# A forget gate's sigmoid computed as 1/(1 + exp(-z)) on two engines, in an RG-LRU and HGRN2 block on eight cores

### What is the reference?

```python
u = rmsnorm(h, pre_norm_w)                                  # 1024 x 1024
p = einsum('bsd,de->bse', u, w_in)                          # 1024 x 6144
lru_x, lru_gate, q, f_raw, v, hgrn_gate = split(p)
...
lb = lower_bounds
f = lb + (1.0 - lb) * sigmoid(f_raw)                        # 8 heads of 128 channels
o = hgrn2_chunked(silu(q), heads(1.0 - f), v, log(f))       # recurrence per head
y_hgrn = rmsnorm(o, gnorm_w) * silu(hgrn_gate)
y = concatenate([y_lru, y_hgrn]) @ w_out                    # 1024 x 1024
h = h + rmsnorm(y, post_norm_w)
```

### What was edited?

The forget gate's sigmoid is replaced by exp(-z) on ScalarE, and an addition of one and a reciprocal on VectorE, in place in `K`. ScalarE's exponential and logarithm share a function table, which the loop over the heads now keeps, except in head 3, where the sigmoid of another gate still needs its own.

```diff
                 def forget_gate(h):
                     act.wait_ge(f_scaled, h + 1)
-                    A(K[:], K[:], ACT.Sigmoid).then_inc(f_sigmoid_ready, 1)
+                    A(K[:], K[:], ACT.Exp, scale=-1.0).then_inc(f_exp_ready, 1)
...
                 for h in range(NH):
-                    table(SIGMOID)
+                    table(LOG_EXP)
                     if h:
                         keys_by_token(h - 1)
                     forget_gate(h)
                     if h == 3:
+                        table(SIGMOID)
                         gate_sigmoid(1)
-                    table(LOG_EXP)
+                        table(LOG_EXP)
                     log_f(h)
...
+                def sigmoid_of(h):
+                    dve.wait_ge(f_exp_ready, h + 1)
+                    TS(K[:], K[:], 1.0, None, ALU.add).then_inc(f_one_added, 1)
+                    dve.wait_ge(f_one_added, h + 1)
+                    V_.reciprocal(K[:], K[:]).then_inc(f_sigmoid_ready, 1)
...
                     if h == 3:
                         gate_product(1)
+                    sigmoid_of(h)
                     suffix_sums(h)
                     keys(h)
                     decayed_keys(h)
```

More of the change, by code:

```diff
@@ L262, in build @@
         values_ready, f_scaled, f_sigmoid_ready = sems("values_ready f_scaled f_sigmoid_ready")
+        f_exp_ready, f_one_added = sems("f_exp_ready f_one_added")
         first_half_done, last_history_done = sems("first_half_done last_history_done")
```

### What does the profiler show before the change?

How to read it: one execution, slowest core, us unless ns; L and a number is a source line. 1 busy time by engine, 2 the same in 40 slices (tenths; PEclk the granted TensorE clock), 3 DMA queues, 4 the chain that set the end, 5 groups by cost and what they waited for, 6 DMA issues and landing times.

```text
span 406.9 us, 4721 instructions; the slowest of 8 cores (406.1 to 406.9 us)
## 1 busy us (share of the span) xinstructions
PE 399.6 (98%) x1918; PEld 335.1 (82%) x1918; DVE 237.5 (58%) x260; ACT 253.3 (62%) x247; POOL 57.8 (14%) x100
## 2 busy tenths in 40 slices
PE   8999999999999999999999999999999999999994
PEld 7888888888888888888888888888888888889883
DVE  2798986498696338546254242561433639488942
ACT  4895758676995388794185672970976307348521
POOL 1012871020020001000511201101110100000000
PEclk9999999999999999999999999999999999999999
DMA  7973949559549676645779998599697419838401
GB/s 196 324 261 82 238 89 208 122 89 289 136 83 213 159 155 136 136 90 104 207 142 226 238 213 230 131 215 229 151 215 184 77 27 269 242 112 219 92 0 52
DMA packets 11685, 66.94 MB, mean 165 GB/s; under 512 B 1680, under 2 KB 2192, under 8 KB 5392
## 3 DMA queue, kind: packets, MB, share of 16 engines
q0 software_dynamic: 7488, 50.33, 54.4%
q1 hardware_dynamic: 4032, 16.30, 13.8%
q10 hardware_dynamic: 144, 0.00, 0.0%
HBM read 66.11 MB, written 0.52 MB: 164 GB/s over the span
## 4 chain that ended last, share of the span: by engine, by line
PE 96%; DMA 2%; DVE 0%; ACT 0%; SPq 0%; DVEq 0%; issue 0%
PE prod L1402 35%; PE prod L1414 21%; PE mix L1468 11%; PE mix L1414 8%; PE prod L1596 5%; PE prod L1354 5%; PE mix L1354 3%; DMA R<-xT 2%; PE mix L1493 2%; PE prod L1493 2%; PE mix L1484 2%; PE mix L1506 1%; PE mix L1477 1%; PE mix L1580 0%; PE mix L1571 0%; PE mix L1579 0%
## 5 line engine op out<-in xcount | busy, mean ns | idle before, releaser
L1402 PE MATMUL prod<-xh,hi 128*128 128x512 f32 x208 | 81.5, 392 | 0.0
L1402 PE MATMUL prod<-xh,lo 128*128 128x512 f32 x208 | 81.0, 390 | 0.0
L1402 PE MATMUL prod<-xl,hi 128*128 128x512 f32 x208 | 81.0, 389 | 0.0
L595 ACT ACTIVATE lo<-hi 128x2048 fp32r<-128x2048 f32 x22 | 41.5, 1904 | 22.1 <-DMA hi<-pairs 22.1
L1414 PE MATMUL prod<-hi,xh 128*128 128x512 f32 x128 | 50.2, 392 | 0.0
L1414 PE MATMUL prod<-lo,xh 128*128 128x512 f32 x128 | 49.9, 390 | 0.0
L1414 PE MATMUL prod<-hi,xl 128*128 128x512 f32 x128 | 49.8, 389 | 0.0
L1402 PEld LDWEIGHTS prod<-xh,lo 128*128 128x128 f32 x208 | 39.0, 188 | 8.2
L1402 PEld LDWEIGHTS prod<-xl,hi 128*128 128x128 f32 x208 | 39.1, 188 | 8.0
L1402 PEld LDWEIGHTS prod<-xh,hi 128*128 128x128 f32 x208 | 39.1, 188 | 7.9
L580 ACT ACT_TABLE_LOAD x27 | 34.6, 1283 | 1.7 <-PEq L1688 1.3
(11 more groups left out here) (247 smaller groups left out, 743.8 us busy)
## 6 DMA issues: line engine op xcount, KB each, us to landing
hi<-pairs POOLq DMA_DIRECT2D x22, 1024.0 KB, 7.6
lo<-pairs POOLq DMA_DIRECT2D x22, 1024.0 KB, 10.1
WO<-w_out SPq DMA_DIRECT2D x3, 2048.0 KB, 10.1
gwh<-gates POOLq DMA_DIRECT2D x4, 512.0 KB, 8.3
gwl<-gates POOLq DMA_DIRECT2D x4, 512.0 KB, 5.9
WO<-w_out SPq DMA_DIRECT2D x2, 1024.0 KB, 8.0
XC<-xT SPq DMA_DIRECT2D x3, 512.0 KB, 13.4
R<-xT SPq DMA_DIRECT2D x4, 256.0 KB, 6.4
```

The lines of the kernel that those rows point to most:

```text
L595: A(lo[i][:], hi[i][:], ACT.Copy, scale=-1.0).then_inc(minus_high, 1)
L1402: ins = M(product(g)[:, half * HALF:(half + 1) * HALF], w[:, i % 2, k], u[:, half, k], start=(first and k == 0), stop=(last and k == KD - 1))
```

### How fast was the old version?

| | before |
|---|---|
| median of 3 runs | 408.89 us (408.24 to 430.45) |
| profiled execution | 408.64 us |
| its span, slowest core | 406.9 us (all cores 406.1 to 406.9) |
| TensorE (PE) busy | 399.6 us, 98% |
| VectorE (DVE) busy | 237.5 us, 58% |
| ScalarE (ACT) busy | 253.3 us, 62% |
| ACT table loads | 27, 34.6 us, 1283 ns each |
| chain that ended last | PE 96%, DMA 2% |
| granted TensorE clock | 0.995 to 0.999 on all cores |

### What was expected?

TensorE, busy 98% of the span, was taken to bound the kernel; each chain grows by 5.3 us (head 3: 8.3), and the excess over slack sums to 16.4 us of waits, plus about 1 us for weights: 426 us, range 410 to 441.

### What happened to the run time?

Change in run time: +7.0%.

| | before | after |
|---|---|---|
| median of 5 runs each | 408.7 us | 437.29 us |
| ratio | 1 | 1.0702 (95% interval 1.0688 to 1.0715) |
| span of the profiled execution, slowest core | 406.9 us | 435.4 us |
| VectorE busy | 237.5 us | 295.4 us |
| ScalarE busy | 253.3 us | 238.0 us |

The change made the kernel 28.6 us (7%) slower. The page of the kernel after: busy time, TensorE and its clock in 40 slices, and the chain that ended last.

The account below looks back on a forecast made before the run.

Parts of the forecast that it names:

- a reciprocal of eight cycles per column: Other case for VectorE's reciprocal: it takes 8 to 9 us, five heads pay 3 us more each, near 441 us.
- the chain from the forget product to the decayed keys has 2 to 4 us of slack in five heads: Slack before TensorE's transposes: 2.1 us in head 0, 2.8 in head 3, 3.8 in head 5, 2.2 in heads 6 and 7.
- The saved table loads are worth nothing by themselves: On ScalarE, about 14 saved loads buy nothing by themselves; one 1.28 us load per head leaves the chain.
- The reciprocal at 5.6 us, from 8 columns: VectorE's reciprocal of 1,024 columns costs 4.7 us more than the 0.85 us addition, about 5.6 us.
- the 37 ns: Reciprocal of 8 columns, 203 ns, beside 166 for a tensor-scalar; the difference read as 4.6 ns per column.
- The waits for keys at 16.4 us: TensorE waits for decayed keys in heads 0, 3, 5, 6 and 7: 3.2, 5.5, 1.5, 3.1 and 3.1 us.
- the gate's share of the chain, put at 3 us: Head 3's chain now also holds the gate's table load, sigmoid and product, about 3 us that ran beside it.
- what stands between the waits, put at 1 us: Beyond the waits for keys, about 1 us for weights whose negated copies come later on ScalarE.
- The strongest other side: Reciprocal about 1.1 us, chain grows 0.8 us, inside slack except head 3; kernel stays 409 to 410 us; within 2% 0.17.

### Why was the prediction right on side and cause, and 11 us short?

The forecast was 426 us, range 410 to 441, slower with chance 0.81; the kernel took 437.29 us beside 408.7.

The 11 us missing are 3.1 us of waits for keys and 8 us of what stands between these waits. The upper end of the range was drawn for another case, a reciprocal of eight cycles per column, 8 to 9 us, that costs five heads 3 us more each. That case did not come true, the reciprocal took 6.55 us; that 437.29 lies inside the range owes something to luck.

**The main cause: one VectorE reciprocal of 6.55 us per head, on the chain that TensorE waits for.** With a multiplication in its place, everything else of the change kept, the kernel took 410.33 us: the reciprocal is 27.0 of the 28.6 us. With half of its columns it took 417.6 us.

**TensorE bounds the kernel before, and the chain from the forget product to the decayed keys has 2 to 4 us of slack in five heads: right.** TensorE waited in exactly heads 0, 3, 5, 6 and 7, and in none of 1, 2 and 4. That before it waited for nothing there did not mean the chain had room for 6 us more.

**The saved table loads are worth nothing by themselves: right.** ScalarE made 12 loads fewer (15.4 us of busy time), and the kernel without the reciprocal took 410.33 us, not less than before. The forecast still took 1.28 us per head off the chain. A load did leave the place between ScalarE's first step and the logarithm, but that needed no saving: with 14 loads put back behind the exponential, beside the reciprocal, the time was 438.13 us, 0.8 us more, since ScalarE stood idle there.

**The reciprocal at 5.6 us, from 8 columns: right in kind, 0.95 us short.** The prediction read the 37 ns by which an 8-column reciprocal exceeds an 8-column tensor-scalar as time per column, 4.6 ns on top of the addition's. Measured were 6554 ns for 1,024 columns and 3353 for 512, that is 6.25 ns per column, where the addition took 694 ns for 1,024. The 8-column row itself (203 ns) fits that line, 0.15 us fixed and 8 columns at 6.25 ns; what misled was to take the fixed parts of the two instructions as equal, where an estimate from 166 ns for 8 columns and 694 for 1,024 gives the tensor-scalar 10 ns more. The Trainium skill, "VectorE: DVE Perf Modes", section "First, the fixed hardware budget", says that a reciprocal runs an iterative divide with a repeat count of 8 in VectorE's pipe. The trace agrees that each column costs several times an addition's; a factor of exactly 8 does not show, 6554 to 694 ns being 9.4 and including fixed parts.

**The waits for keys at 16.4 us: 19.5 measured.** Forecast were 3.2, 5.5, 1.5, 3.1 and 3.1 us for heads 0, 3, 5, 6 and 7; measured 4.75, 5.64, 2.14, 5.00 and 1.99. The longer reciprocal adds 0.95 us to each head's chain and the shorter addition (0.69 us, not 0.85) takes 0.15 back. In head 3 little of that shows, as the gate's share of the chain, put at 3 us, was about 2.5: the chain grew by 18.8 - 10.2 = 8.6 us where 8.3 were forecast. The sum also treated ScalarE's first step as fixed behind the product, and it is not: in head 0 the exponential began 2.7 us behind the scaling's start and not 1.8, as a table load now stands before it, and in head 6 3.1 us, as two weights' negated copies and the copy of the last head's keys stand in ScalarE's order ahead of it. Head 7's wait is short only because TensorE was itself slow before it.

**The step that failed: what stands between the waits, put at 1 us.** Within the changed kernel core 7 points the same way: it kept full clock behind head 0, yet it then waited 2.22 us for a weight where core 5 waited 0.67, and needed 30.1 us from its transposes to that weight where core 5 needed 31.2. In place of the slow matmuls TensorE waited for low halves of weights behind head 0, for ScalarE's copy of the keys behind head 3, and for the next keys behind head 6. By the traces these hang on ScalarE's later steps, which the reciprocal puts off, and not on TensorE's pace: the copies for the weights began at 235.09 us with half clock and at 234.55 without. No run moved these copies by themselves, so this part is read and not tested. So the forecast failed in taking the loop for TensorE's time plus five waits. After the change the VectorE and ScalarE chain sets the pace through most of the loop (the chain that ended last is 71% TensorE in place of 96%), and a delay of one head also reaches TensorE through the weights.

**The clock falls after TensorE has stood still: shown.** Filling the waits removed every half-clock stretch of the loop on all eight cores. The Trainium skill, "TensorE: Matmul & The Clock Gate", part 1, says that the throttled state is the default and that activity releases it; the granted clock of 0.50 behind a wait of 4.75 us and of 1.00 with the wait filled agree.

**The strongest other side, that the 37 ns are latency alone and the reciprocal takes 1.1 us, did not come true**, but its consequence was sized well. With a pass of 0.69 us in its place the kernel took 410.33 us where 409 to 410 were named, and head 3 was the only one whose delay reached TensorE.

What stays open: the 1.7 us are read from traces of one run each and the kernel with the waits filled has two comparable runs, so its gain in total time (0 to 1 us) is not established. Other orders of ScalarE's work, in which the weights' copies come ahead of the late logarithms, were not tried.

### What carries over to other kernels?

Slack is to be read per stage and per head, from the timeline: an engine that never waits can stand 2 us away from waiting, and each head then pays the whole excess. A VectorE reciprocal of a wide tile is dear (6.40 ns per column here against 0.68 for an addition, by their whole times at 1,024 columns); where exponential and logarithm share a table, exp(-ln(1 + exp(-z))) on ScalarE made the same sigmoid for 2.2 us more than one ScalarE pass, and the kernel took 411.82 us. A sum of slow stretches in a trace is no forecast of what their removal gives: before crediting it, look for what else lands just then.

### What did the runs show of the hardware that was not expected?

- The reciprocal's three sizes lie on one line, 0.15 us and 6.25 ns per column: 203 ns for 8 columns, 3353 for 512, 6554 for 1,024. The addition took 694 ns for 1,024.
- Half clock followed TensorE's long waits on all cores but one in head 0 and on all eight in head 3 (5.6 us). A wait's length alone does not tell: in head 0 core 0 fell to half clock around its wait of 3.30 us and core 7, after as long a wait, did not; after head 5's wait of 2.1 us six cores stayed at full clock and two fell. With half of the reciprocal, head 3's wait of 2.4 us was followed by half clock on four cores and by none on four.
- Two ScalarE table loads in a row took 2.57 us, and with 14 loads more behind the exponential the waits for keys were 19.9 us in all, without them 19.5.
